# Nine page tiles instead of six, memory weights in eight pieces, and another order of pooling, first loads and page work in a four-layer decoder trunk

**Trace summary.** The page is one execution under the profiler, slowest core; times in us unless marked ns, Lnnn a source line. Parts: engine busy times, 40 slices in busy tenths (PEclk is TensorE's granted clock), DMA queues, the critical chain, the costliest instruction groups (busy, mean ns, idle before and its releaser), DMA issues.

```text
span 3340.2 us, 53166 instructions; the slowest of 8 cores (3272.6 to 3340.2 us)
## 1 busy us (share of the span) xinstructions
PE 2320.6 (69%) x17879; PEld 1419.7 (43%) x17879; DVE 1430.1 (43%) x3168; ACT 1300.3 (39%) x2678; POOL 682.6 (20%) x726
## 2 busy tenths in 40 slices
PE   1867866878756559568666666586866876666667
PEld 0445533456533224334444444343434444444443
DVE  0445322354214431454545555424264555555534
ACT  1444221343112423433555555422353455555532
POOL 0530433431323124000222212100000122222200
PEclk7888887888878679779888988898988989888888
DMA  7673877864877378433565656421324356665524
GB/s 188 118 132 72 153 154 135 158 130 83 153 138 147 88 159 152 115 81 100 147 161 151 155 139 161 113 61 24 64 63 108 92 161 162 159 162 143 146 53 111
DMA packets 210631, 416.55 MB, mean 125 GB/s; under 512 B 25904, under 2 KB 157240, under 8 KB 205112
## 3 DMA queue, kind: packets, MB, share of 16 engines
q0 software_dynamic: 103504, 159.00, 31.9%
q1 hardware_dynamic: 106864, 254.15, 23.0%
HBM read 478.84 MB, written 93.53 MB: 171 GB/s over the span
## 4 chain that ended last, share of the span: by engine, by line
PE 45%; DMA 20%; DVE 12%; issue 10%; ACT 9%; SPq 3%; POOL 1%; another core or an unknown queue 0%; DVEq 0%; ACTq 0%; POOLq 0%
PE psF L863 32%; DMA s_pgt<-pg_s 7%; DMA s_wsl<-pg_s 3%; DMA s_wsl<-wout 3%; DVE s_hT L1491 2%; PE psF L1236 2%; PE psF L1221 2%; PE psF L1222 2%; ACT s_Pb L1432 2%; DMA qn_s<-s_qst 2%; DVE s_st L1722 2%; DMA s_wsl<-wb 2%; PE psF L1160 1%; ACT s_mP L1335 1%; DVE s_mP L1544 1%
## 5 line engine op out<-in xcount | busy, mean ns | idle before, releaser
L844 POOL DMA_INDIRECT s_pgt<-cache,s_idx x552 | 550.8, 998 | 1363.5 <-PE psF L863 649.6
L863 PE MATMUL psF<-s_mixT,s_wsl 128*128 128x412 bf16 (+2 forms) x2464 | 511.0, 367 | 146.3 <-DMA s_wsl<-wout 103.4
L863 PE MATMUL psF<-s_hT,s_wsl 128*128 128x412 bf16 (+1 forms) x2800 | 533.9, 353 | 74.5 <-DMA s_wsl<-wb 27.4
L1432 ACT ACTIVATE s_Pb<-psF,s_st 128x1024 bf16<-128x1024 f32 (+7 forms) x384 | 318.9, 866 | 302.3 <-DVE s_st L1726 167.1
L1722 DVE TENSOR_REDUCE s_st<-psF 128x1 f32<-128x1024 f32 (+7 forms) x384 | 339.0, 910 | 224.6 <-PE psF L1224 82.0
L863 PEld LDWEIGHTS psF<-s_hT,s_wsl 128*128 128x128 bf16 x2800 | 282.8, 102 | 315.1 <-issue 121.9
L863 PEld LDWEIGHTS psF<-s_mixT,s_wsl 128*128 128x128 bf16 x2464 | 254.0, 105 | 369.4 <-issue 214.1
L1497 DVE SCALAR_TENSOR_TENSOR s_mixT<-s_th,psF 128x412 bf16<-128x412 f32 (+1 forms) x240 | 140.2, 584 | 387.2 <-ACT s_th L1322 321.9
L1221 PE MATMUL psF<-s_kT,s_qnr 128*128 128x512 bf16 (+3 forms) x640 | 241.8, 378 | 31.7 <-ACT s_Pb L1432 28.1
L1293 ACT ACTIVATE s_hT<-s_xT 128x412 bf16<-128x412 f32 (+1 forms) x160 | 86.5, 547 | 430.2 <-DVE s_xT L1559 411.3
L1322 ACT ACTIVATE s_th<-psF 128x412 f32<-128x412 f32 (+1 forms) x240 | 123.6, 515 | 316.0 <-PE psF L863 232.7
(11 more groups left out here) (197 smaller groups left out, 3017.6 us busy)
## 6 DMA issues: line engine op xcount, KB each, us to landing
s_pgt<-pg_s SPq DMA_DIRECT2D x130, 576.0 KB
pg_s<-s_pgt SPq DMA_DIRECT2D x96, 576.0 KB
s_wsl<-pg_s SPq DMA_DIRECT2D x62, 576.0 KB
s_wsl<-wout POOLq DMA_DIRECT2D x16, 768.0 KB
s_pgt<-cache,s_idx POOLq DMA_INDIRECT x552
s_v<-v_s SPq DMA_DIRECT2D x16, 516.0 KB
s_wsl<-memw POOLq DMA_DIRECT2D x8, 1024.0 KB
s_wsl<-wm POOLq DMA_DIRECT2D x8, 1024.0 KB
```

What stands on the lines that cost most here:

```text
L844: po.indirect_dma_start(out=pg_ap(c)[:, g * ROW:(g + 1) * ROW], out_offset=None, in_=cache_d[:, :], in_offset=bass.IndirectOffsetOnAxis(id ...
L863: ins = pe.matmul(out, a, b, start=(first and i == 0), stop=(final and i == len(pairs) - 1))
L1432: act.activation(out=Pb[:, i % 2, half * 1024:half * 1024 + n], in_=src, func=AF.Exp, bias=st[:, a + 2:a + 3], scale=1.0).then_inc(*mark(' ...
```

**Timings so far.**

- time, median of 3 (lowest to highest): 3319.29 us (3308.22 to 3339.89)
- profiled execution: 3341.51 us, span of the slowest core 3340.2 us
- spans of the cores: 3272.6 to 3340.2 us
- TensorE busy: 2320.6 us, 69%
- VectorE, ScalarE, GpSimd busy: 1430.1, 1300.3, 682.6 us
- first 81 us: TensorE 13.8 us busy, DMA 82%
- 81 to 1340 us, layers 0 and 1, shared keys and values, start of layer 2: TensorE 918.3 us busy, granted clock 0.83
- 1570 to 2157 us and 2625 to 3202 us: the two attention stages
- TensorE's waits for group weights (`wb`): 27.4 us in 4 waits
- DMA traffic: 416.55 MB, mean 125 GB/s
- HBM read, written: 478.84 MB, 93.53 MB
- indirect page transfers (GpSimd): 552 into `pg`, 88 into the weight places

**Computes.**

```python
def trunk(x, pos, pool_prev, ckv_past, krope_past, mem_k, mem_v, ...):   # 4 layers; prompt 8 x 2048 rows, sample 32 x 4 rows, 1024 wide
    for l in range(DEPTH):
        if l == 2:
            ckv_new, krope_new = shared_latent_kv(x, pos, ...)      # 256 + 64 numbers of a position, used by layers 2 and 3
            # sample: put behind 16384 past positions of the paged cache (128 pages of a sequence)
        h = rmsnorm(x, g_norm[l])
        if l < 2:
            u, gate_t, q_m, gate_m = split(h @ w_in_a[l])
            tok = pool_mix(cat(prev, u), ...)      # trailing mean over 2/4/8/16 minus itself, then a 256 x 256 product per group
        else:
            c_q, gate_t, q_m, gate_m = split(h @ w_in_b[j])
            tok = mla_mix(c_q, pos, ckv_all, krope_all, ...)        # 8 heads, causal, low-rank queries, softmax
        mem_o = mem_attend(q_m, mem_k[l], mem_v[l])                 # 4 heads over 256 memory tokens
        x = x + cat(tok * silu(gate_t), mem_o * silu(gate_m)) @ w_out[l]
    return rmsnorm(x, g_final), pool states, ckv_new, krope_new

# cache_ckv (5120, 128, 256), cache_krope (5120, 128, 64), page_table (32, 128)
# memory keys and values of the prompt: rmsnorm(mem_prompt, g) @ w_mem_k / w_mem_v, 256 x 512 per layer, also outputs
```

**Change tried.**

- In the attention stages nine page tiles are on chip: the four of `pg` and five new ones (`px`) in the room of the transposed weights that shrink from four buffers to two and beside it. The weight places take no pages. A group's `pO` asks for tiles 4k+9 to 4k+12 (before 4k+6 to 4k+9).
- In layer 2's attention each tile that was gathered there is also stored (`pgkeep`, 32 stores); layer 3's attention loads all 128 tiles and gathers none.
- In a unit the four page parts have other places: the transposes now come after the product with the values of the unit before.
- The value weights for the samples' last product go into a key buffer at unit 114; the output weights after the attention wait for pages 116 and 121 to 123 only.
- The memory weights (2 x 1 MB a layer) come in eight pieces of 256 KB into the tails of the two weight places, which shorter weights leave free; `wkT` likewise.
- In layers 0 and 1 the memory attention is spread by the cost of the steps between its parts and not by their number; the group weights `wb` and `wa` are given back ahead of the pooling steps.
- At the start the first weights and the first x chunk are asked for ahead of the memory tokens, and layer 0's memory queries are mixed with the memory projection.

```diff
@@ -43,6 +43,15 @@
 MOVED = [i for i in range(NTILES) if moved(i)]
 
 
+RING = [('pg', 0), ('pg', 1), ('pg', 2), ('pg', 3), ('px', 0), ('px', 1), ('px', 2), ('px', 3), ('px', 4)]
+RING_END = {121: ('px', 1), 122: ('px', 2), 123: ('px', 3), 124: ('px', 0), 125: ('pg', 0), 126: ('pg', 1), 127: ('pg', 2)}
+
+
+def ring_slot(i):
+
+    return RING_END.get(i, RING[i % 9])
+
...
@@ -122,31 +131,44 @@
         store_moved(mover['piece'] // 4)
         mover['on'] = False
 
-    def wload(src, idx, n):
+    over = []
+
+    def wload(src, idx, n, also=()):
+
+
         w = claim('wsl', rot('wsl', 2))
-        add('wload', src=src, idx=idx, n=n, w=w)
+        if n > 3072:
+            w.tail = claim('wtl', w.s)
+        add('wload', src=src, idx=idx, n=n, w=w, also=over.pop(0) if over else list(also))
+        return w
+
+    def tload(src, idx, where=None):
+        w = claim(*(where or ('wtl', rot('wtl', 2))))
+        add('wload', src=src, idx=idx, n=1024, w=w, also=over.pop(0) if over else [])
         return w
 
     def norm(tag, c):
         rs = add('norm', tag=tag, c=c, ps=fixed(6), rs=claim('rs', c % 2))['rs']
         add('h', tag=tag, c=c, rs=rs)
+
+    first_places = [('wtl', 1), ('wq', 0), ('wq', 1), ('wq', 2)]
+    first_pieces = []
 
     def memproj(l):
         add('memin', l=l)
         yield
         add('mnorm', l=l, ps=bank())
         yield
-        w = wload('memw', (l, 0), 4096)
-        for h in range(4):
-            add('mk', l=l, h=h, w=w, ps=bank(2), kf=claim('kf', h % 2))
-            yield
-        add('wdone', w=w)
-        w = wload('memw', (l, 1), 4096)
-        for kt in range(2):
-            add('mv', l=l, kt=kt, w=w, ps=bank(2), kf=claim('kf', kt))
-            yield
-        add('wdone', w=w)
+        for n in range(8):
+            w = tload('memw', (l, n // 4, n % 4), first_places[n % 4] if l == 0 else None)
+            if l == 0:
+                first_pieces.append(w)
+            add(('mk', 'mv')[n // 4], l=l, h=n % 4, w=w, ps=bank(2), kf=claim('kf', n % 2))
+            add('wdone', w=w)
+            if n < 7:
+                yield
         add('end', name=('mem', l))
+        yield
 
     def memory_units(l, period, lag, movers_go):
...
@@ -187,25 +209,30 @@
         add('cmload', l=l, pg=cm_of[l])
 
     def memory_columns(l, qdst):
-        w = wload('wm', (l, 0), 4096)
-        for c in range(5):
-            for h in range(4):
-                add('qm', l=l, h=h, c=c, dst=qdst + h, w=w, wo=h * 128, ws=512, ps=bank())
-        add('wdone', w=w)
-        w = wload('wm', (l, 1), 4096)
+        if l:
+            w = wload('wm', (l, 0), 4096)
+            for c in range(5):
+                for h in range(4):
+                    add('qm', l=l, h=h, c=c, dst=qdst + h, w=w, wo=h * 128, ws=512, ps=bank())
+            add('wdone', w=w)
+        w = wload('wm', (l, 1), 4096, first_pieces[5:8] if l == 0 else ())
         for c in range(5):
             for h in range(4):
                 add('gate', l=l, c=c, dst=8 + h, w=w, wo=h * 128, ws=512, ps=bank())
         add('wdone', w=w)
 
     def a_layer(l):
-        add('enter', name=('mem', l))
         spT = add('spT', l=l, sp=claim('spT', 0))['sp']
         memory_columns(l, 0)
-        back = memory_units(l, 3.3, 1, True)
-
-        def between():
-            next(back, None)
+        add('enter', name=('mem', l))
+        back = memory_units(l, 4.2, 2, True)
+        past = [0]
+
+        def between(kind):
+            past[0] += COST[kind]
+            while past[0] >= 10:
+                past[0] -= 10
+                next(back, None)
         for gi, g in enumerate(GROUPS):
             if gi == 2:
                 for _ in back:
...
@@ -213,25 +240,26 @@
             wa = wload('wa', (l, g), 2560)
             for kq in range(4):
                 add('wp', l=l, g=g, kq=kq, w=wa, ps=bank())
-                between()
+                between('wp')
             wb = wload('wb', (l, g), 4096)
             if gi == 1:
                 cmload(l)
             for c in range(5):
                 for oc in range(2):
                     add('gate', l=l, c=c, dst=2 * g + oc, w=wb, wo=2048 + oc * 128, ws=256, ps=bank())
-                    between()
-            add('vs', l=l, g=g, w=wa, ps=bank(), spT=spT)
+                    between('gate')
+                if c == 0:
+                    add('vs', l=l, g=g, w=wa, ps=bank(), spT=spT)
+                    add('wdone', w=wa)
+            add('u31', l=l, g=g, w=wb, ps=bank(), u=claim('u31', g % 2))
+            add('wdone', w=wb)
             for tt in range(0, 16, 2):
                 add('v', l=l, g=g, tt=tt, ps=bank())
-                between()
-            add('u31', l=l, g=g, w=wb, ps=bank(), u=claim('u31', g % 2))
-            add('wdone', w=wa)
-            add('wdone', w=wb)
+                between('v')
             for q in range(4):
                 for oc in range(2):
                     add('band', l=l, g=g, oc=oc, q=q, ps=bank())
-                    between()
+                    between('band')
             add('bands', l=l, g=g, ps=bank())
         add('spdone', sp=spT)
...
@@ -300,10 +328,11 @@
         tiles = {}
 
         def pgload(i):
-            s = i % 6
-            c = claim('pg', s) if s < 4 else claim('wsl', s - 4)
+            stored = moved(i) or j == 1
+            c = claim(*ring_slot(i), marks=1 if stored else 2)
+            c.marks = 1 if stored else 2
             tiles[i] = c
-            if moved(i):
+            if stored:
                 add('pgload', j=j, i=i, pg=c)
             else:
                 direct.extend(Step('gather', j=j, i=i, g=g, pg=c) for g in range(4))
@@ -316,11 +345,13 @@
         qload(0)
         qload(1)
         qload(2)
-        for i in range(6):
+        for i in range(4):
+            pgload(i)
+        kvload(1)
+        for i in range(4, 9):
             pgload(i)
         while direct:
             direct_piece()
-        kvload(1)
         units = [(h, qb) for h in range(8) for m in range(8) for qb in (m, 15 - m)]
         st = {}
 
@@ -335,7 +366,7 @@
 
         def Tt(i):
             h, qb = units[i]
-            st['PT', i] = claim('PT', i % 4)
+            st['PT', i] = claim('PT', i % 2)
             bs = [fixed(4 + rot('tb', 2)) for _ in range(1 if qb < 8 else 2)]
             add('T', j=j, i=i, h=h, qb=qb, ps=bs, p=st[i], pt=st['PT', i], dve=(qb >= 10))
 
@@ -351,9 +382,10 @@
         weight = [qb + 4 for _, qb in units]
         total = sum(weight)
 
-        def sample(after):
+        def sample(place):
+
             k, part = divmod(ss['part'], 4)
-            if ss['part'] >= ss['acc'] or k >= 32 or (part == 1) != after:
+            if ss['part'] >= ss['acc'] or k >= 32 or place not in ((0, 1), (2,), (1,), (0, 1))[part]:
                 return
             ss['part'] += 1
             if part == 0:
@@ -361,6 +393,8 @@
                     direct_piece()
                 ss['s'] = fixed(7)
                 add('pS', j=j, k=k, ps=ss['s'], pg=[tiles[4 * k + b] for b in range(4)])
+                if j == 0:
+                    add('pgkeep', i=4 * k + 1, pg=tiles[4 * k + 1])
             elif part == 1:
                 add('pX', j=j, k=k, ps=ss['s'])
             elif part == 2:
@@ -368,7 +402,7 @@
             else:
                 add('pO', j=j, k=k, ps=fixed(7), pg=[tiles[4 * k + b] for b in range(4)])
                 for b in range(4):
-                    t = 4 * k + 6 + b
+                    t = 4 * k + 9 + b
                     if t < NTILES:
                         pgload(t)
         S(0)
@@ -376,18 +410,21 @@
             ss['acc'] += 128.0 * weight[i] / total
             if i + 1 < 128:
                 S(i + 1)
-            sample(False)
+            sample(0)
             if i > 1:
                 OT(i - 2)
             if i > 0:
                 V(i - 1)
-            sample(False)
...
+            sample(1)
             direct_piece()
             Tt(i)
-            sample(True)
+            sample(2)
             direct_piece()
             if i % 16 == 2 and 1 <= i // 16 < 7:
                 kvload(i // 16 + 1)
+            if i == 114:
+                kvc['vl'] = claim('kv', 0)
+                add('vlload', kv=kvc['vl'])
             if i % 4 == 2:
                 n = i // 4
                 if n + 3 < 32:
...
@@ -396,44 +433,47 @@
         V(127)
         ss['acc'] = 999
         while ss['part'] < 128:
-            sample(ss['part'] % 4 == 1)
+            sample((0, 2, 1, 0)[ss['part'] % 4])
         OT(127)
-        w = wload('wvl', (), 2048)
-        add('fin', j=j, l=l, ps=[fixed(7) for _ in range(2)], w=w)
-        add('wdone', w=w)
+        add('fin', j=j, l=l, ps=[fixed(7) for _ in range(2)], w=kvc['vl'])
+        over.extend([[tiles[i] for i in (116, 121, 122, 123)]] * 4)
         add('end', name=('ph', l))
 
     def b_layer(l):
         j = l - 2
-        add('enter', name=('lat', 0) if j == 0 else ('mem', 3))
+        if j == 0:
```

(133 more changed lines are left out.)

34 lines of the change are left out of this document (17 added, 17 removed).

**Outcome.** The kernel now needs 9.6% less time.

The changed kernel takes 2995.94 us (median of 4, 2973.96 to 3090.58) where the kernel before takes 3313.76 us beside it. The ratio is 0.904, with a 95% interval of 0.897 to 0.912: some 318 us faster. In some executions of every kernel the cores of one die have a lower granted clock and take longer (3090.58 us here); the medians given are of all executions, and ratios and runs set side by side leave these out. The profiled execution has a slowest core of 3002.2 us, and its mean granted clock is 0.896 (0.854 before). TensorE is busy for 2250.2 us and no longer 2320.6.

The account below looks back on a forecast made before the run. It took the attention stages as bound by waits in TensorE's order, no unit being full. Gains of 180 + 30 + 50 + 15 + 15 = 290 us, less 40, gave 3319 - 250 = 3069; predicted 3070 us, range 2980 to 3190.

Parts of the forecast that it names:

- Nothing was full, so the waits could be taken away: Attention stages: no unit is full, TensorE's ordered waits bind; 199 us of page-load waits go with nine tiles.
- The transposes behind another unit's work: Attention stages: moving the transposes removes TensorE's 103.7 us of waits for the softmax weights on ScalarE.
- The factor of 60% on 303 us: Attention stages: of up to 303 us of waits, 180 us counted, since ScalarE and VectorE get busier and unit waits grow.
- 40 us taken off for a clock that may sink and transfers that collide: Whole kernel: 40 us deducted from the 290 us gain, for a lower clock when TensorE stands less and colliding transfers.
- 50 us for the dense weights: Dense stages: memory weights in small pieces and group weights given back early save 50 us, with DMA 68% busy.
- 30 us behind the attentions: After the attentions: value and output weights no longer wait for the last pages, 30 us saved in all.
- 15 us from an earlier first product: Start of the kernel: an earlier first product saves perhaps 15 us of the first 81, where TensorE is busy for 14.
- 15 us from memory attention spread by cost: Memory attention: spreading it by cost saves 15 us.
- The 32 stores, 19 MB, of the first attention: First attention stage: 32 added stores of 0.59 MB, 19 MB, which DMA at 55% can take.

**Why the prediction was right in direction and range, and where its steps missed.**

**The main cause.** The kernel became 318 us faster, 3313.76 to 2995.94 us, above all because nine page tiles instead of six are on chip in the attention stages. With only the number of places put back to six, the kernel took 0.959 of the time before and not 0.904, some 182 us more, and the two stages took 593 and 551 us and not 487 and 485 us. All else that changed in the stages brings nothing in sum, with six places at least: they take 1144 us together then, and took 1140 before the change. A load can start only when the last user of its place is done. With six places, two of a group's four tiles had to wait for the value product of the group just before, and TensorE stood for 3.2 us on average in each of 62 groups; with nine, that user lies more than a group back, and TensorE waited for no stored page. The second cause is the memory weights in eight pieces with room of their own: they leave the two weight places to the output weights, whose 103.4 us of waits vanished. With the memory weights whole again in the weight places, and their projection started one chunk later, as before, the kernel took 3095.04 us, some 105 us more, all of it in the three stretches with an output product beside a memory projection, and 78.3 us of waits for output weights came back. The room and the earlier start were not tried apart.

**Nothing was full, so the waits could be taken away: right for the page waits.** The prediction read from 55% DMA and 53% ScalarE and VectorE that the attention stages were bound by waits in TensorE's order. They shortened from 567 and 573 to 487 and 485 us, with ScalarE and VectorE at 61 to 63%, as said. The Trainium skill, "Perfetto Trace Analysis", section Optimization Strategy, says of "Consistent bubbles", the same gap over and over in a stretch, that they can mean too little on-chip memory for the next tile. This case agrees: 62 waits for stored pages of 3.2 us before, none with nine places, 61 of 3.5 us with six.

**The transposes behind another unit's work: the step that failed.** The prediction counted 103.7 us of waits for the softmax weights as part of what could be removed, with the 199 us for pages. That wait did fall to 11.0 us, but it bought nothing. With the transposes alone put back, the kernel took 2993.99 us, the same as with all of the change; with six places, old and new order took the same within 1%. Both waits are for ScalarE. TensorE skips one and meets the other at the next unit's scores, where the exponentials of the unit before are still running: 164.0 us there and 11.0 us at the transposes in the new order, 133.1 and 54.0 us in the old. The two waits traded before the change already: the slowest core had 28.1 and 103.7 us, core 0 51.1 and 59.5 us. The factor of 60% on 303 us gave 180 us, and the stages gave 168 us; that these are close is luck, for the right reckoning is another. On the profiled cores 199 us of page waits, 93 us of the wait for the softmax weights and 54 us of TensorE's busy time, as its clock rose, went away; 136 us of waits for the exponentials and 28 us for ScalarE's copies of the transposes came. That leaves 182 us, and the two stages of these cores became 183 us shorter.

**40 us taken off for a clock that may sink and transfers that collide: wrong in sign.** The granted clock in the attention stages rose from 0.88 to 0.94 and TensorE's busy time for the same matmuls fell by 24 and 30 us; with the places alone put back to six, 27 and 14 us of it came back, at clocks of 0.87 and 0.91. The granted clock is a mean: in the changed kernel's record of the profiled core TensorE stands either at its full 2.4 GHz or at half, 1.2 GHz. From the means, some 60 of the first stage's 500 us were at half with nine places, and some 158 of 608 us with six. Page scores, which follow the stops for pages, took up to 634 ns with six places (median 586 ns in the first stage, 389 ns in the second), and with nine none took more than 391 ns in the first. The Trainium skill, "TensorE: Matmul & The Clock Gate", section "HAM oscillation — how this bites in real kernels", describes a loop with a short piece of compute and a DMA wait in turn, in which the clock drops again and again. The trace agrees: the clock in the first stage was 0.87 with the page waits and 0.94 without. The time came out 74 us below the forecast. By the terms, 40 us were taken off in vain, 55 us were too little for the weights and 14 us too little for the pooling stretches, less 35 us that the start missed and 12 us in the stages; that gives 62 us, and the rest is not assigned.

**50 us for the dense weights: too small by half.** The waits for output and memory weights and for the normalized memory came to 103.4 + 51.3 + 42.4 = 197 us before; the prediction counted the first two and the 27.4 us for group weights as what was at stake, and took 50 us because DMA was 68% busy there. What whole memory weights cost was 105 us. DMA in layer 1 rose from 71% to 80%, and TensorE waited there for memory weights for 6.1 us only and for group weights once, 9.8 us.

**30 us behind the attentions, where the value and output weights no longer wait for the last pages: about right.** The stretch after the first attention shortened by 46 us, of which the memory weights are 27, and that after the second by 11 us, which leaves some 30 us. No run took this part alone.

**15 us from an earlier first product: wrong in sign.** TensorE works 28 us in the first 81 us where it worked 14, but the first memory scores of layer 0 come at 176 us and not at 155. Up to there TensorE now waits 31.6 us for the first x chunk, which has to land and be squared, and 30.8 us in five waits of some 6 us for VectorE's normalized chunks, since the sum of squares of a chunk now stands right ahead of its own query products. It waits 9.4 us for small pieces of the memory weights, which stand between the query products, and 11.3 us for the second half of the weights for memory queries and gates, whose load is held back until the last of these pieces is used. Which of these costs the 20 us was not tried.

**15 us from memory attention spread by cost: not shown.** The wait that this was to shorten stayed, 149.2 us after 140.5. The two pooling stretches, which hold it, did shorten by 16 and 13 us, and the earlier release of the group weights lies in them too (waits of 27.4 us fell to 19.9); no run separates them.

**The 32 stores, 19 MB, of the first attention, which DMA at 55% can take: carried, as said.** DMA rose to 83% of that stage, and the stage is still only 2 us longer than the one without stores and gathers. This holds with nine places; with six, the stage with the stores was 42 us longer than the other (593 against 551 us).

**What to carry to other kernels.**

When an engine stands for the same few microseconds at every turn of a loop and the DMA engines are far from full, count the places of the ring against what one turn needs. Where the issuing engine walks its list on its own, as here, a load starts when its place is free: with nine places kept, asking for each tile later in the list, six tiles ahead and not nine, left the stages at 483 and 484 us. Before two waits on the same engine's path are added up, ask what the next wait on the producer would be; a wait for ScalarE that is stepped around came back at the next product that needs ScalarE. A load that shares places with a stream of others costs more than its own wait: with the memory weights back in the weight places, their own wait grew by 11 us, that of the output weights by 78 us. So weights that are used a piece at a time are best given room that the stream doesn't use.

**What the runs showed of the hardware that was not expected.**

Waits of some 3.5 us for pages cost more than their length. With six places TensorE's page waits were 211 us, and the page-score matmuls behind them in the stage with stores took a median of 586 ns, against 384 ns without such waits; TensorE was busy for 27 us longer in that stage and for 14 us in the other, where fewer than half of these matmuls were slow. With nine places TensorE stops as often, 125 times for the exponentials where it was 61 for pages and 64 for exponentials, but for at most 2.3 us, and the clock stayed at 0.94.
